# Encoder layer on eight cores: order of the first loads, new places for values of heads 1 to 3, projection groups in two banks

**Trace summary.** The page is one execution under the profiler, slowest core; times in us unless marked ns, Lnnn a source line. Parts: engine busy times, 40 slices in busy tenths (PEclk is TensorE's granted clock), DMA queues, the critical chain, the costliest instruction groups (busy, mean ns, idle before and its releaser), DMA issues.

```text
span 4620.3 us, 78739 instructions; the slowest of 8 cores (4611.5 to 4620.3 us)
## 1 busy us (share of the span) xinstructions
PE 4505.1 (98%) x31256; PEld 2276.0 (49%) x31256; DVE 1245.4 (27%) x2190; ACT 2158.1 (47%) x3082; POOL 271.1 (6%) x476
## 2 busy tenths in 40 slices
PE   7999999999999999989999999999999999999999
PEld 3444444444445555445555555555444444444444
DVE  1222222222223555411111111233222222222222
ACT  2122222222223555489999999998222222222221
POOL 1000000000001222200000000000000000000000
PEclk9999999999999999999999999999999999999999
DMA  9633333333135666471111112324211111111110
GB/s 174 112 82 80 80 80 80 80 80 80 58 103 138 136 138 144 92 174 55 55 55 50 50 55 94 130 90 161 101 55 55 53 58 55 55 55 55 54 54 30
DMA packets 144953, 391.26 MB, mean 85 GB/s; under 512 B 22736, under 2 KB 46096, under 8 KB 143312
## 3 DMA queue, kind: packets, MB, share of 16 engines
q1 hardware_dynamic: 92688, 227.03, 17.0%
q0 software_dynamic: 51904, 159.20, 15.3%
HBM read 318.42 MB, written 141.87 MB: 100 GB/s over the span
## 4 chain that ended last, share of the span: by engine, by line
PE 87%; ACT 7%; DMA 3%; issue 2%; DVE 1%; POOL 0%; DVEq 0%; SPq 0%; ACTq 0%; POOLq 0%
PE ps L381 20%; PE ps L308 19%; PE ps L311 19%; PE ps L1294 10%; ACT a_P L1301 7%; PE ps L786 5%; PE ps L1317 4%; PE tp L1239 3%; PE ps L716 1%; DMA f1wg<-ffn_w_gate 1%; PE ps L719 1%; PE tp L285 1%; DMA f1wd<-ffn_w_down 1%; PE ps L927 1%; PE ps L905 1%
## 5 line engine op out<-in xcount | busy, mean ns | idle before, releaser
L1301 ACT ACTIVATE a_P<-ps 128x1024 bf16<-128x1024 f32 x1280 | 1184.3, 1092 | 30.5 <-PE ps L1294 28.3
L1294 PE MATMUL ps<-a_QT,a_KT 112*128 112x512 bf16 x2560 | 774.0, 384 | 49.1 <-DMA a_V<-V_d 10.5
L1317 PEld LDWEIGHTS ps<-a_V,a_P 128*128 128x128 bf16 x10240 | 487.4, 98 | 306.0 <-issue 2.7
L1317 PE MATMUL ps<-a_V,a_P 128*128 128x65 bf16 x10240 | 524.9, 194 | 0.1
L308 PE MATMUL ps<-f1xnT,f1wg 128*128 128x512 bf16 x2112 | 500.5, 380 | 0.7 <-ACT f1xmT L292 0.7
L308 PE MATMUL ps<-f2xnT,f2wg 128*128 128x512 bf16 x2112 | 498.9, 379 | 1.4 <-ACT f2xnT L292 1.4
L311 PE MATMUL ps<-f1xnT,f1wu 128*128 128x512 bf16 x2112 | 499.6, 379 | 0.0
L311 PE MATMUL ps<-f2xnT,f2wu 128*128 128x512 bf16 x2112 | 498.9, 379 | 0.0
L326 ACT ACTIVATE f1stmp<-ps 128x512 f32<-128x512 f32 x264 | 157.6, 597 | 700.1 <-PE ps L311 700.0
L326 ACT ACTIVATE f2stmp<-ps 128x512 f32<-128x512 f32 x264 | 157.6, 597 | 693.5 <-PE ps L311 693.4
L381 PE MATMUL ps<-f1wd,f1hT 128*128 128x512 bf16 x2112 | 465.8, 379 | 3.2 <-DVE f1hmT L334 1.6
(11 more groups left out here) (161 smaller groups left out, 3097.9 us busy)
## 6 DMA issues: line engine op xcount, KB each, us to landing
f1res<-xin SPq DMA_DIRECT2D x50, 512.0 KB, 6.5
f2res<-x_d SPq DMA_DIRECT2D x50, 512.0 KB, 4.5
x_d<-f1res POOLq DMA_DIRECT2D x48, 512.0 KB, 6.2
m_xin<-x_d SPq DMA_DIRECT2D x48, 512.0 KB, 5.8
a_x<-x_d SPq DMA_DIRECT2D x48, 512.0 KB, 3.3
x_d<-a_x POOLq DMA_DIRECT2D x48, 512.0 KB, 3.0
y<-f2res POOLq DMA_DIRECT2D x48, 512.0 KB, 3.0
f1xin<-xin SPq DMA_DIRECT2D x46, 512.0 KB, 5.5
```

What stands on the lines that cost most here:

```text
L1294: ins = nc.tensor.matmul(sbank[:, j * 512:(j + 1) * 512], lhsT=KT[h][:, kt * 128:(kt + 1) * 128], rhs=QT[qc % 2][:, h, :], start=True, sto ...
L1301: ins = nc.scalar.activation(out=Pb[:, pi % NPB, :], in_=sbank, func=AF.Exp, scale=SCALE)
L1317: ins = nc.tensor.matmul(ob[:, qs, :], lhsT=Pb[:, pi % NPB, j * 512 + qs * 128:j * 512 + (qs + 1) * 128], rhs=V[h][:, kt0 + j, :], start=( ...
```

**Timings so far.**

- median of 3 runs: 4621.82 us
- profiled execution: 4621.64 us, span 4620.3 us (slowest core)
- spans of the 8 cores: 4611.5 to 4620.3 us
- granted TensorE clock, mean: 0.997 on every core
- busy: TensorE, ScalarE, VectorE, GpSimd: 98%, 47%, 27%, 6%
- DMA: 391.26 MB, mean 85 GB/s
- longest work chain, share by engine: PE 87%, ACT 7%, DMA 3%
- attention, first to last product with the values: 1970.8 to 3204.4 us

**Task.**

```python
x = x + 0.5 * swiglu(rms_norm(x, ffn1_norm), ffn1_w_gate, ffn1_w_up, ffn1_w_down)
z = rms_norm(x, mix_norm) @ w_in
b_gate, c_gate, h, q_lat, kv_lat, k_rope_raw = jnp.split(z, cuts, axis=-1)
y_conv = b_gate * conv3_centred(c_gate * h, conv_w)
y_att = latent_attention(q_lat, kv_lat, k_rope_raw, ...)      # 8 heads, softmax over all keys
x = x + jnp.concatenate([y_conv, y_att], axis=-1) @ w_out
x = x + 0.5 * swiglu(rms_norm(x, ffn2_norm), ffn2_w_gate, ffn2_w_up, ffn2_w_down)
y = rms_norm(x, final_norm)                                    # 16 meta rows dropped
```

**Modification.** Three edits. At the start, the norm's gain is loaded after the second block of rows instead of after the first, and GpSimd waits for the second block of rows before its first weight transfer, where it waited for the third before its second pair of transfers. At the seam to attention, the key and value places are laid out anew: values of heads 1 to 3 (and more) lie where the mixing stage keeps its convolution inputs and gates, and SyncE waits for the stores of those alone before it issues values of head 1 and then keys and values of heads 2 and 3; the wait for all stores follows, then the output weights. In the projection, groups use two PSUM banks in turn, the second being the bank of the transposes of attention's output; waits are added for that sharing.

```diff
@@ ffn_phase, first loads
             for x in range(n0):
                 load(x)
-                if x == 0:
+                if x == 1:
                     tk_g = (s_gB, s_gB.sig(nc.sync.dma_start(out=gB, in_=g_d.partition_broadcast(128)), 16))
             for i, (pg, pu) in enumerate(L["pairs"]):
-                if i == 1:
-                    WT(nc.gpsimd, xl_n[2])
+                if i == 0:
+                    WT(nc.gpsimd, xl_n[1])
                 tk = [gq.dma(p.rearrange("p j c f -> p (j c f)"), w_d[k][:, i * 2048:(i + 1) * 2048])
@@ mix_phase, end
         after["pe"] = [(s, s.n) for s in (s_mm, s_z, s_tp)]
+        after["ub"] = ub_tok[10] + ub_tok[11]
@@ places
-KOFF = [106496, 90112, 98304] + [114688 + 8192 * i for i in range(5)]
-VOFF = [206848] + [155648 + 4160 * i for i in range(7)]
+KOFF = [106496, 90112, 98304, 114688] + [152000 + 8192 * i for i in range(4)]
+VOFF = [206848] + [122880 + 4160 * i for i in range(7)]
@@ attn_phase
     ytp = tp[0]
-    wob = [tp[1].bitcast(F32).rearrange("p a b -> p (a b)")]
+    wob = [tp[1].bitcast(F32).rearrange("p a b -> p (a b)"), tp[0].bitcast(F32).rearrange("p a b -> p (a b)")]
@@ o_tr
         if a == 0:
             W(nc.tensor, s_nm, 8 * (tile + 1))
+            W(nc.tensor, s_or, 8 * tile)
             W(nc.vector, s_om, 8 * tile)
@@ o_mm
-            W(nc.tensor, s_yc, 2 * tile + 1 + s_ // 2)
+            W(nc.tensor, s_yc, 2 * tile + (1 if i == 0 else 2))
             W(nc.tensor, s_or, 8 * tile + i - len(wob) + 1)
@@ attn_phase, loads at the seam
     load_k(0, 1)
+    for tk in mx["ub"]:
+        WT(nc.sync, tk)
+    load_v(0, 1)
     load_k(0, 2)
+    load_v(0, 2)
+    load_kv(0, 3)
     gq.drain(nc.sync)
-    load_v(0, 1)
-    load_v(0, 2)
     s_w.sig(nc.sync.dma_start(out=wo.rearrange("p n d -> p (n d)"), in_=T["w_out_b"]), 16)
     load_uv(0)
-    for h in range(3, 8):
+    for h in range(4, 8):
         load_kv(0, h)
```

**Effect.** The kernel needs nearly the same time, 0.36% less.

The changed kernel takes 4605.1 us (median of 6 runs; the lowest 4601.9), the kernel before 4622.11 us beside it: 17.0 us less. The ratio is 0.9964 with a 95% interval of 0.9948 to 0.998, so the gain lies between 9 and 24 us.

The account below looks back on a forecast made before the run. Attention was taken as a race between ScalarE's exponentials and TensorE, with ScalarE the limit once the bank wait goes. Terms of 11 + 5 + 1 = 17 us gave 4605 us, with 4597 to 4613 us expected in 8 of 10 cases.

Parts of the forecast that it names:

- the projection's second bank: Attention's stretch with 2048 keys: two projection banks in turn remove TensorE's 28 bank waits, ScalarE becomes the limit; 11 us gained.
- the seam: Seam to attention: values of head 1 issued earlier, less wait, some given back to late output weights; net 5 us gained.
- the start: First loads: weights issued some 12 us earlier, but DMA engines are full, so a longer wait follows later; 1 us gained.
- 99% of the shorter stretch: Stretch with 2048 keys: ScalarE's 225.4 us at 99% busy make 227.6 us, so up to 12 us of 240 go.
- 3.5 us of wait: Seam: values of head 1, issued near 1970, land near 1988, leaving some 3.5 us of TensorE's 10.5 us wait.
- the clock gives back 1 us: Seam: 1 us won from a clock that falls less.
- the give-back of 3 us: Seam: output weights queue behind keys and values of heads 2 and 3, costing 3 us of new wait.

**Why the prediction was right.**

4605 us was forecast and 4605.1 us measured, with a range of 4597 to 4613 us. The terms were 11 us from the projection's second bank, 5 us from the seam and 1 us from the start. Measured by stage they are 12.4, 5.5 and -2.0 us on the mean of the cores of one execution of each kernel; over all kernels measured the last two are about 6.6 and -0.9 us, the last not told apart from nothing. The mechanisms of the two large terms were right. That the sum came out to 0.1 us is luck: the larger terms were sized too small, and the small one had the wrong sign or none.

**The main cause: TensorE no longer waits for the projection's bank in the stretch with 2048 keys.** This was forecast from ScalarE's idle time there, 6% against 1% in the stretch with 4096 keys, and not from TensorE's share, which was 96% in both. The program of TensorE has the scores of the next block behind a group's first matmul. As it came to that matmul before VectorE had emptied the one bank, the scores were late too (3001.55 below, behind the matmul at 3001.33), and ScalarE ran out of work. The kernel before, in the timeline (start us, us, engine, line, what, idle before):

```profile
2999.72 0.59 PE L1239 MATMUL tp<-a_wo,a_yT 128*128 128x512 bf16 x2
3000.15 0.60 PE L1294 MATMUL ps<-a_QT,a_KT 112*128 112x512 bf16 x2
3000.49 0.69 DVE L1248 TENSOR_TENSOR a_x<-tp,a_x 128x512 f32<-128x512 f32 x1 [6.41 <-PE tp L1239]
3000.59 0.41 PE L1317 MATMUL ps<-a_V,a_P 128*128 128x65 bf16 x8
...
3001.33 0.38 PE L1239 MATMUL tp<-a_wo,a_yc 128*128 128x512 bf16 x1 [0.34 <-DVE a_x L1248]
3001.55 0.60 PE L1294 MATMUL ps<-a_QT,a_KT 112*128 112x512 bf16 x2
...
3002.18 6.61 ACT L1301 ACTIVATE a_P<-ps 128x1024 bf16<-128x1024 f32 x7 [0.37 <-PE ps L1294]
```

The last two matmuls of a group end at 3000.3, the add runs from 3000.49 to 3001.18, and the next group can't start before 3001.33; ScalarE idles 0.37 us for it. The kernel after, the same place in the pattern:

```profile
3013.31 0.60 PE L1241 MATMUL tp<-a_wo,a_yT 128*128 128x512 bf16 x2
3013.74 0.60 PE L1296 MATMUL ps<-a_QT,a_KT 112*128 112x512 bf16 x2
3014.08 0.69 DVE L1250 TENSOR_TENSOR a_x<-tp,a_x 128x512 f32<-128x512 f32 x1 [4.66 <-PE tp L1241]
3014.17 0.41 PE L1319 MATMUL ps<-a_V,a_P 128*128 128x65 bf16 x8
3014.42 0.29 PE L1327 MATMUL ps<-a_VM,a_PM 128*128 128x65 bf16 x4
3014.55 0.38 PE L1241 MATMUL tp<-a_wo,a_yc 128*128 128x512 bf16 x1
```

The next group's first matmul starts at 3014.55, while the add still reads the other bank until 3014.77. With the two banks alone the kernel's second slot (the stretch with 2048 keys) took 249.6 us instead of 262.0 us, and the time was 0.9974 of before, 12 us. With one bank, but a block without projection between the groups, the waits were gone too and 7.1 us of the 12.4 us came; with two banks and those same places the slot was the same to 0.1 us. So it is the wait that cost, not the number of banks.

The exponentials show the price of each wait. In one tile of the kernel before (core 6), most of the 63 steps from the start of one exponential to the next take 0.90 to 0.92 us, but 7 take 1.32 to 1.39 us, as many as a tile has of those waits. After the change none of these 7 is left, and the tile is 3.1 us shorter, 0.44 us for each. (Two steps around the meta rows are long in both kernels.) The term was 11 us and measured 12.4 us: the row of waits said 8.1 us, and the forecast was right to go by ScalarE's lost time instead.

One number of that step was off, without harm. The forecast let ScalarE's 225.4 us of work fill 99% of the shorter stretch. One tile, kernel before and after, same core:

```profile
3008.18:3073.92 65.74, 62.91 (x762) 38.20 (x761) 21.35 (x44) 61.86 (x67) 2.13 (x4) 1.00 0.29 96
```

```profile
2999.74:3062.36 62.62, 61.80 (x762) 37.87 (x761) 21.34 (x44) 61.13 (x67) 2.13 (x4) 1.00 0.30 100
```

ScalarE is 97.6% busy of the tile after, not 99%; but its busy time has fallen too, from 61.86 to 61.13 us for the same 67 instructions, since exponentials that follow one another start every 0.90 us, while one that stands alone takes 1.02 us. The two deviations nearly cancel. TensorE is 98.7% busy of that tile, so these shares don't tell which of the two now sets the time.

The Trainium skill, in "PSUM — Partial Sum Buffer", section "Summary: rules for kernel authors", advises to read PSUM during a matmul from a different bank. In this trace add and matmul, in different banks, overlap for 0.2 us; no run here lets them meet in one bank.

**The seam: 5 us forecast, 5.5 to 6.6 us measured, with other parts than forecast.** The step was: values of head 1 land near 1988 instead of 1994.9, 3.5 us of wait are left of 10.5, the output weights then come late and cost 3 us of new wait, and the clock gives back 1 us. With the new places and load order alone the time was 0.9986 of before, 6.5 us. The first half of the step held: on the core that had waited 10.5 us the values were issued at 1970.04 and landed 16.6 us later, at 1986.7. But two sizes were off, and both misses nearly cancel. The 10.5 us were those of the slowest core; the mean over the cores was 6.7 us (4.0 to 10.5), and after the change it is 1.1 us. And the give-back of 3 us didn't come. The output weights did land later, as forecast: at 2003.0 us on the mean of the cores (2001.3 to 2004.9) after 1998.6 us (1991.6 to 2003.6) before, since the keys and values of head 3, 1416 KB, now stood ahead of them. But TensorE had no need of them by then: it waited for that first normalisation on one core only, 0.8 us. On the core of the rows below the time didn't move, 2003.79 us in both kernels. Their load, kernel after (timeline, start us, us, engine, line):

```profile
1988.65 0.34 SPq L1376 DMA_DIRECT2D a_wo<-w_out_b  x1
...
2003.79 0.18 DVE L1337 RECIPROCAL a_rec<-ps 128x4 f32<-128x4 f32 x1 [37.13 <-DMA a_wo<-w_out_b]
```

Windows of that core show why 1416 KB more cost so little. First the kernel before (start:end, length, busy us of PE, PEld, DVE, ACT, POOL, clock, DMA share, GB/s):

```profile
1970.00:1980.00 10.00, 9.35 (x93) 5.04 (x91) 0.00 (x0) 8.41 (x11) 1.27 (x2) 0.85 1.03 90
1980.00:1990.00 10.00, 4.26 (x50) 2.47 (x50) 0.00 (x0) 5.45 (x6) 0.00 (x0) 0.84 0.68 229
1990.00:2000.00 10.00, 4.93 (x37) 2.76 (x38) 0.00 (x0) 3.07 (x3) 0.00 (x0) 0.50 0.87 259
```

then the kernel after:

```profile
1970.00:1980.00 10.00, 4.26 (x24) 1.93 (x24) 0.00 (x0) 2.73 (x4) 1.27 (x2) 0.52 1.03 120
1980.00:1990.00 10.00, 9.31 (x103) 5.23 (x103) 0.00 (x0) 9.77 (x11) 0.00 (x0) 0.96 1.01 291
1990.00:2000.00 10.00, 9.35 (x115) 5.55 (x114) 0.00 (x0) 10.00 (x12) 0.00 (x0) 1.00 1.04 290
```

The DMA engines were 68% and 87% busy between 1980 and 2000, as SyncE held everything back until the last store had landed; now they are full. By the mean rates of the rows that is 5.8 MB in 30 us before (90, 229 and 259 GB/s over 10 us each) and 7.0 MB after (120, 291, 290). The same rows show the clock: 0.50 in the ten us in which the long wait ends (1990 to 2000) before, 1.00 there after. What is left of low clock after (0.52 from 1970 to 1980) goes with a wait of 6.2 us for the meta rows' loads, which ends at 1975.7 on this core. What the clock alone gave was not measured; 1 us was forecast.

**The start: 1 us forecast, none measured.** The forecast said that an earlier first product becomes a longer wait for the down weights, as the DMA engines are full. So it was. Kernel before, one core, timeline of the first down products:

```profile
121.89 4.48 PE L381 MATMUL ps<-f1wd,f1hT 128*128 128x512 bf16 x20 [1.60 <-DVE f1hmT L334]
127.95 0.61 PE L381 MATMUL ps<-f1wd,f1hT 128*128 128x512 bf16 x2 [1.58 <-DMA f1wd<-ffn_w_down]
```

Kernel after, the same core:

```profile
117.81 2.19 PE L381 MATMUL ps<-f1wd,f1hT 128*128 128x512 bf16 x9
122.43 0.59 PE L381 MATMUL ps<-f1wd,f1hT 128*128 128x512 bf16 x2 [2.43 <-DMA f1wd<-ffn_w_down]
127.72 1.01 PE L381 MATMUL ps<-f1wd,f1hT 128*128 128x512 bf16 x2 [4.70 <-DMA f1wd<-ffn_w_down]
```

TensorE is 6 us ahead at 122 us, and both kernels start the products with the last pair of down weights at 127.7 to 128.0 us. The last of the down weights landed at 126.2 us on the mean of the cores before and at 126.8 us after (127.6 and 127.7 us over all kernels with the old and the new order), though the bulk of the weight transfers was issued 7 to 11 us earlier. The DMA engines had not been idle before it in the old order either, at a share of 0.99 to 1.05 from 12 to 22 us on every core of both kernels. With that order alone the waits for the down weights were 6.2 to 10.3 us, and the stage ended no sooner; with the old order put back into the changed kernel it took 4607 us beside 4625.5 us of the kernel before, the ratio of the whole change. What the forecast left out is the clock: over 5 us from 123 and 5 us from 128 the granted clock was 1.00 and 1.00 before, 0.59 and 0.73 after, between its two levels of 2.4 and 1.2 GHz, after TensorE had been busy for 0.30 us of the first of these stretches only, and 3.42 us before. Two matmuls take 1.01 us there instead of 0.61 us. The Trainium skill says in "DMA: Bandwidth & Descriptors", section "Issuing engines are not separate DMA queues", that transfers issued from different engines share the same DMA engines. The trace agrees: rows from SyncE and weights from GpSimd together keep the share near 1 up to there, and the end of the stream didn't move.

**What to carry to other kernels.**

Where two engines take turns, size a wait of one by the idle time of the other that it causes, compared with a stretch of the same work without the wait: 28 waits of 0.3 us were worth 12.4 us, since each came in the engine that feeds the other, and that one was nearly full. A second buffer and a gap in the schedule take the same wait away, but the gap costs what it crowds together elsewhere (5.3 us here). And before loads are reordered, look whether the last byte of the stream can come sooner: if the DMA engines are full until then, a start 5 us earlier is given back as a wait at the end; if they idle behind a wait for stores, as at the seam, issuing earlier is worth it.

**What the runs showed of the hardware that was not expected.**

- The cost of an interruption of TensorE is more than the recorded wait: 8.1 us recorded in 28 waits, 12.4 us gained without them, 0.44 us each.
- Delays too short for the rows of waits add up as well: with two blocks of seven that hold two projection matmuls, 16 exponentials of a tile start 0.1 to 0.3 us late, with one such block 10 do, and that was worth 5.3 us in the slot.
- One idle time of a few us in TensorE was followed by work at the lower of its two clocks: after a wait of 4.70 us for the down weights the first two matmuls took 1.01 us instead of 0.61, and the granted clock was 0.73 over the next 5 us. On the same core two matmuls after a wait of 2.43 us took 0.59 us.
- Loads of only 2 to 3.5 KB each, of the meta rows' keys and values, held TensorE for up to 10.7 us at the seam (the kernel with one bank and a free block between groups, one core) and for nothing on others. Their landing differs between cores and runs, not between kernels, as far as seen; what makes it late was not tried.
